# A mixture-of-experts block on one core: the gate/up passes of two column halves, taken in turn with a lag of four units

## The chip, the cores and the metric

One core of a Trainium2 chip runs the whole program. The metric is the device time of one execution in microseconds (us), the median of several executions. Engines: PE is TensorE, DVE is VectorE, ACT is ScalarE, POOL is GpSimd, SP is SyncE. SP computes nothing here; it issues the transfers (DMAs) from main memory, and sixteen DMA engines carry them out.

## The reference, cut to what matters

```python
h = rmsnorm(x)                                  # x: 512 tokens x 1024, float32
...                                             # gated DeltaNet heads and causal pooling, one output projection
x = x + mix @ w_out
logits = rmsnorm(x) @ w_router + b_router       # 32 experts, each token takes 4
for each expert e, over its tokens xb:
    gu   = xb @ w_gate_up[e] + b_gate_up[e]     # 1024 -> 2048: 1024 gate and 1024 up columns
    gate = min(gu[:, :1024], 7);  up = clip(gu[:, 1024:], -7, 7)
    act  = (up + 1) * gate * sigmoid(1.702 * gate)
    y    = act @ w_down[e] + b_down[e]          # 1024 -> 1024
out = rmsnorm(x + sum of the 4 weighted y of each token)
```

All weights are float32: 8 MB of gate/up and 4 MB of down weights for each expert, 403 MB in all, and each is read once.

## The kernel before

The first 300 us compute the attention part, the router and the tables of which token goes to which expert. The change is in what follows, the experts.

**Blocks.** The tokens of an expert are cut into blocks of 32 (`SLOTS`). `expert_block(g, e)` on PE does one block g of expert e: `gate_up_bias`, the gate/up products, `gather` and `numbers` (fetching the tokens of the next block), `down`. An expert with 3 blocks goes through its weights three times, from SBUF. The experts are visited in an order worked out on the chip, which puts a large and a small one in turn.

**Units and the ring.** A unit is 1 MB of weights: units 0 to 7 (`NGU`) of an expert are its gate/up rows, 128 input features each, units 8 to 11 are its down rows. SBUF holds a ring of 20 units (`RING`), so unit u of one expert is followed, in the same slot, by the unit that stands 20 later: units 0 to 3 make room for units 8 to 11 of the next expert visited, and units 4 to 11 for units 0 to 7 of the one after it.

**Loading.** SP runs `refill(e)` for each expert, in order of the units. For unit u it waits twice, then issues the load that takes the slot: for the semaphore `w_used`, which counts the units that PE is done with, to say that unit u was used in the last block of its expert; and for the load issued four before it to have landed (`AHEAD = 4`), so that at most four loads are under way.

```python
sp.wait_ge(w_used, used + (u + 1))
sp.wait_ge(slot_in[landed % RING], (landed // RING + 1) * 16)
load_unit(following[n // NU - e], n % NU, n % RING)
```

**Gate/up on PE.** The 2048 result columns are made in two halves of 1024, each of 4 x 128 gate and 4 x 128 up columns; half 0 accumulates in PSUM bank 0 and half 1 in bank 3 (`gu_bank`). One pass is one unit times one half: four matmuls (`Q = 4`, one for each group of 32 PSUM partitions), which the profile records as eight, since each float32 product takes two. Before the change PE makes the eight passes of half 0 over units 0 to 7, then the eight of half 1. Each pass first waits for its unit to have landed (`landed`). The end of half 0 is told by `gu_half`; each pass of half 1 adds one to `w_used`, so a unit is released by its pass of half 1.

**What reads the halves.** `swiglu_half(g, half)` on DVE (L1216 to L1224, with a sigmoid on ACT, L785) waits for `gu_half` (half 0) or for `w_used` to reach the eighth unit (half 1). `down` needs half 0's result for units 8 and 9 and half 1's for units 10 and 11. In the first block (g = 0) DVE also builds, between its two halves, the one-hot matrix `hot` for which PE's next `gather` waits.

Of the kernel before, what the change touches and what calls it, by code (L numbers as in the profile page):

```python
# [18 lines left out]
P = 128  # L19
# [13 lines left out]
SLOTS = 32  # L33
Q = P // SLOTS
# [10 lines left out]
NGU = KD  # L45
NU = KD + KD // 2
RING = 20
AHEAD = 4
EARLY = 2


def moe_block(nc, x, attn_norm_w, w_in, conv_w, a_log, dt_bias, dn_norm_w, pool_w, pool_scale, w_out,
# [3 lines left out]
    with ctx:  # L56
        def sb(name, shape, dt=F32):
            return ctx.enter_context(nc.sbuf_tensor(name, shape, dt))

        def sem(name):  # L60
            return ctx.enter_context(nc.semaphore(name))


        ring = sb("ring", [P, RING * UNIT])
        late = ring[:, EARLY * UNIT:]

# [130 lines left out]
        xgT = cat[:, 2304:2560]  # L197
# [8 lines left out]
        ps = ctx.enter_context(nc.psum_tensor("ps", [P, 8, 512], F32))  # L206

        def bank(b, a=None):
            v = ps[:, b, :]
            return v.rearrange("p (a b) -> p a b", a=a) if a else v  # L210

        def gu_bank(half):

            return (0, 3)[half]

        def quarter(v, q, half):

            return v.rearrange("p s (j r) -> p s j r", r=P)[:, :, 4 * half:4 * half + 4, SLOTS * q:SLOTS * (q + 1)]

        def bc(v, n, at):  # L220
# [34 lines left out]
        info_step, slot_ok, seld_ok, sel_step, hot_ok, gat_ps, idx_ps, gu_half, xgt_ok = [sem(n) for n in (  # L255
            "info_step", "slot_ok", "seld_ok", "sel_step", "hot_ok", "gat_ps", "idx_ps", "gu_half", "xgt_ok")]
        gub_used, w_used, gc_ok, uc_step, sg_ok, act_ok, actt_ok, dnb_used, ys_ok, scattered, rowi_ok = [sem(n) for n in (
            "gub_used", "w_used", "gc_ok", "uc_step", "sg_ok", "act_ok", "actt_ok", "dnb_used", "ys_ok",
            "scattered", "rowi_ok")]
# [28 lines left out]
        def slot_of(j, u):  # L288

            return (NU * j + u) % RING, (NU * j + u) // RING  # L290
# [21 lines left out]
        def group(a):  # L312
            return slice(NC // 2 * a, NC // 2 * (a + 1))
# [1032 lines left out]
        def _(pe):  # L1346
            mm, tr = nc.tensor.matmul, nc.tensor.transpose
            def x_transposed(b, k, to):

                return tr(bank(to)[:, b * P:(b + 1) * P], xs[:, b, k * P:(k + 1) * P], ident)  # L1350

            pe.wait_ge(const_ok, 3)
            for b in range(TB):
                pe.wait_ge(x_in[b], 16)
                for k in range(KD - 1):
                    last = x_transposed(b, k, k)
# [7 lines left out]
            for b in range(TB):  # L1364
                pe.wait_ge(xdiag_ok, b + 1)
                last = mm(bank(7)[:, b * P:(b + 1) * P], ones, xdiag[:, b, :], start=True, stop=True)
            last.then_inc(rrow_ps, 1)
            pe.wait_ge(hraw_ok, 1)
            for b in range(TB):
                last = x_transposed(b, KD - 1, 2)  # L1370
# [47 lines left out]
            def rows(hh):  # L1418
                return slice(CH * hh, CH * (hh + 1))

            def chunk_of(v, n, h):
                return v[:, h, CH * n:CH * (n + 1)]
# [173 lines left out]
            for n in range(NCH):  # L1596
                for hh in range(2):
                    last = mm(ps[rows(hh), 7, 4 * n:4 * n + 4], ba_part[:, CH * n:CH * (n + 1)], S4[:, hh:2 * H:2],
                              start=True, stop=True)
# [4 lines left out]
            for i, c in enumerate((causal, same, first, second)):  # L1604
                last = mm(ps[:, 7, 64 + i * NC:64 + (i + 1) * NC], c, gt[:, 8], start=True, stop=True)
# [3 lines left out]
            for a in range(2):  # L1609
                last = mm(bank(2 + a, 8), same, GUM[:, group(a)], start=True, stop=True)  # L1610
# [10 lines left out]
            for a in range(2):  # L1621
                last = mm(bank(2 + a, 8), later, BI[:, group(a)], start=True, stop=True)
# [21 lines left out]
            for n in range(NCH):  # L1644
                for hp in range(2):
                    for hh in range(2):
                        c = 2 * n + hp
                        last = mm(ps[rows(hh), 6, c:c + 1], chunk_of(sqq, n, 2 * hp + hh), ones[:, 0:1], start=True, stop=True)
# [86 lines left out]
            def counts_spread():  # L1735

                pe.wait_ge(ebc_ok, 1)
                for i in range(2):
                    last = mm(ps[:, 4, i * E:(i + 1) * E], pml[0:E, i, :], key[0:E, 1, :], start=True, stop=True)
                last.then_inc(tab_ps, 1)  # L1740
# [8 lines left out]
            def gather(count, free, hot=hot, landing=False):  # L1749

                pe.wait_ge(hot_ok, count)
                if free is not None:
                    pe.wait_ge(xgt_ok, free)
                for b in range(TB):
                    for n in range(3):
                        if landing:
                            pe.wait_ge(h2p_ok, 6 * b + 2 * n + 2)
                        for q in range(Q):
                            rows = h2p[n][:, b, :].rearrange("p (j r) -> p j r", r=P)[:, :, SLOTS * q:SLOTS * (q + 1)]
                            last = mm(ps[SLOTS * q:SLOTS * (q + 1), 2, 0:QD].rearrange("p (j i) -> p j i", i=SLOTS),  # L1760
                                      hot[:, b, 0, :], rows, start=b == 0 and n == 0, stop=b == TB - 1 and n == 2)
                last.then_inc(gat_ps, 1)

            def numbers(free, hot=hot, gie=gie):

                if free is not None:
                    pe.wait_ge(slot_ok, free)
                for b in range(TB):
                    last = mm(ps[:, 7, 0:6], hot[:, b].rearrange("p q s -> p (q s)"), gie[:, b], start=b == 0,
                              stop=b == TB - 1)  # L1770
                last.then_inc(idx_ps, 1)

            def landed(e, u):
                slot, turn = slot_of(e, u)
                pe.wait_ge(slot_in[slot], (turn + 1) * 16)
                return ring[:, slot * UNIT:(slot + 1) * UNIT].rearrange("p (s c) -> p s c", s=2)

            def gate_up_bias(g):

                bias = bias3[:, 0:2 * D].rearrange("p (s c) -> p s c", s=2)  # L1780
                pe.wait_ge(xgt_ok, g + 1)
                if not isinstance(g, int):
                    pe.wait_ge(actt_ok, 2 * g)
                for half in range(2):
                    for q in range(Q):
                        last = mm(ps[SLOTS * q:SLOTS * (q + 1), gu_bank(half), 0:2 * P].rearrange(  # L1786
                            "p (s j i) -> p s j i", s=2, j=4), selu[:, :], quarter(bias, q, half), start=True, stop=False)
                last.then_inc(gub_used, 1)

            def gate_up(e, half):  # L1790

                for u in range(NGU):
                    w = landed(e, u)
                    for q in range(Q):
                        last = mm(ps[SLOTS * q:SLOTS * (q + 1), gu_bank(half), 0:2 * P].rearrange(  # L1795
                            "p (s j i) -> p s j i", s=2, j=4), xgT[:, SLOTS * u:SLOTS * (u + 1)],
                            quarter(w, q, half), start=False, stop=u == NGU - 1)
                    if half:
                        last.then_inc(w_used, 1)
                    elif u == NGU - 1:  # L1800
                        last.then_inc(gu_half, 1)

            def down(g, e):

                pe.wait_ge(seld_ok, g + 1)
                if not isinstance(g, int):
                    pe.wait_ge(ys_ok, g)
                for q in range(Q):
                    last = mm(ps[SLOTS * q:SLOTS * (q + 1), 1, 0:QD], seld[:, :],
                              bias3[:, 2 * D + q * QD:2 * D + (q + 1) * QD], start=True, stop=False)  # L1810
                last.then_inc(dnb_used, 1)
                for u in range(NGU, NU):
                    w = landed(e, u)
                    pe.wait_ge(actt_ok, 2 * g + (1 if u < NGU + 2 else 2))
                    for i in range(2):
                        c = 2 * (u - NGU) + i
                        for q in range(Q):
                            last = mm(ps[SLOTS * q:SLOTS * (q + 1), 1, 0:QD],  # L1818
                                      actT[:, c // 4, SLOTS * (c % 4):SLOTS * (c % 4 + 1)],
                                      w[:, i, q * QD:(q + 1) * QD], start=False, stop=c == KD - 1)  # L1820
                    last.then_inc(w_used, 1)

            def expert_block(g, e):

                gate_up_bias(g)
                gate_up(e, 0)
                gate_up(e, 1)
                gather(g + 2, g + 1)
                numbers(g + 1)
                down(g, e)  # L1830
# [2 lines left out]
            pe.wait_ge(bias_home, 2 * 16)  # L1833
            pe.wait_ge(sel_step, 1)
            gate_up_bias(0)
            gate_up(0, 0)
            gate_up(0, 1)
            counts_spread()
            gather(2, 1)
            pe.wait_ge(gi_ok, 1)  # L1840
# [6 lines left out]
            with pe.Fori(1, blocks_first) as g:  # L1847
                expert_block(g, 0)
# [32 lines left out]
```

## Time and profile before

| | us |
|---|---|
| median of 3 runs (1340.79 to 1341.43) | 1340.98 |
| the profiled execution | 1337.52 |
| its span, first to last instruction | 1335.8 |
| PE busy | 1254.5 (94%) |
| DVE busy | 524.8 (39%) |
| ACT busy | 194.7 (15%) |

The profiled execution has 1.7 us around its span and lies 3.5 us below the median of the timed runs. The share of busy time is an average: in the part with the experts, from about 345 us to 1310 us, both PE and the DMA engines are busy almost throughout.

### The profile page before, as it was taken

The page shows a single profiled execution, that of the slowest core. Times are in us where ns is not written, and L with a number is a line of the kernel's source. Part 1 is how long each engine was busy: PE and PEld are TensorE (multiplying, and loading weights), DVE is VectorE, ACT ScalarE, POOL GpSimd, SP SyncE. Part 2 cuts the span into 40 slices and gives each one's busy share as a digit, 9 for nine tenths or more (in the row PEclk, how much of TensorE's full clock was granted, in tenths as well). Part 3 has the DMA queues.
Part 4 walks back from the last instruction along what each step waited for, and adds up shares of the span by engine and source line. Part 5 has one row for each costly group of instructions (what it writes and reads, how often), then busy time and mean ns, then how long its engine had stood idle before and what let it go on. Part 6 is the DMA issues. An engine that isn't in the chain of part 4 may idle for free.

```text
span 1335.8 us, 52693 instructions
## 1 busy us (share of the span) xinstructions
PE 1254.5 (94%) x21803; PEld 739.6 (55%) x21803; DVE 524.8 (39%) x1741; ACT 194.7 (15%) x444; POOL 163.1 (12%) x265
## 2 busy tenths in 40 slices
PE   7999999987998999999999999999999999988881
PEld 4546655444555656555655656555656556645551
DVE  5553223446332433433433433333433433422238
ACT  4421124231000000000000000000000000000002
POOL 4100420133100001000000110000100100100100
PEclk9999999998999999999999999999999999999996
DMA  7453141518799999999999999999999999999997
GB/s 237 142 189 110 33 174 60 193 53 331 306 418 417 410 402 416 409 416 404 416 405 417 405 418 404 418 401 418 410 415 405 405 417 410 416 418 417 418 421 273
DMA packets 96886, 455.70 MB, mean 341 GB/s; under 512 B 11057, under 2 KB 23018, under 8 KB 63498
## 3 DMA queue, kind: packets, MB, share of 16 engines
q1 hardware_dynamic: 92784, 445.69, 82.9%
q0 software_dynamic: 3888, 8.40, 1.7%
q8 instruction: 84, 1.38, 0.4%
q14 instruction: 24, 0.20, 0.0%
q10 hardware_dynamic: 106, 0.04, 0.0%
HBM read 432.53 MB, written 23.27 MB: 341 GB/s over the span
## 4 chain that ended last, share of the span: by engine, by line
DMA 55%; PE 40%; DVE 2%; issue 1%; SPq 1%; ACT 0%; POOL 0%; ACTq 0%; POOLq 0%; DVEq 0%
DMA ring<-in_w_gate_up_dram 33%; DMA ring<-in_w_down_dram 21%; PE ps L1795 12%; PE ps L1386 11%; PE ps L1818 4%; PE ps L1406 4%; PE ps L1760 2%; PE ps L1447 2%; PE ps L1440 1%; DMA x_rows_dram<-cat,rowi 1%; PE ps L1786 0%; DMA ring<-x_rows_dram 0%; SPq L347 0%; DVE ring L1341 0%; DMA ring<-in_ffn_norm_w_dram 0%
## 5 line engine op out<-in xcount | busy, mean ns | idle before, releaser
L1795 PE MATMUL ps<-ring,cat 128*32 128x256 f32 x9856 | 556.8, 384 | 19.3 <-DMA ring<-in_w_gate_up_dram 19.3
L1795 PEld LDWEIGHTS ps<-ring,cat 128*32 128x32 f32 x9856 | 305.0, 111 | 242.6 <-DMA ring<-in_w_gate_up_dram 24.1
L1818 PE MATMUL ps<-ring,cat 128*32 128x256 f32 x4928 | 283.5, 379 | 14.0 <-DMA ring<-in_w_down_dram 13.6
L1818 PEld LDWEIGHTS ps<-ring,cat 128*32 128x32 f32 x4928 | 146.3, 110 | 122.2 <-DMA ring<-in_w_down_dram 22.5
L1386 PE MATMUL ps<-hbuf,ring 128*128 128x512 f32 x320 | 145.9, 602 | 0.4 <-DVE hbuf L857 0.4
L1200 DVE TENSOR_REDUCE wslot<-ps 128x2 f32<-128x6 f32 x77 | 12.6, 164 | 325.7 <-ACT cat L790 324.5
L567 POOL DMA_INDIRECT pair_rows_dram<-cat,rowi x75 | 74.7, 996 | 481.4 <-ACT cat L790 481.4
L785 ACT ACTIVATE cat<-cat 128x128 f32<-128x128 f32 x154 | 47.7, 310 | 538.9 <-DVE cat L1216 538.9
L1760 PE MATMUL ps<-hbuf,cat 128*32 128x256 bf16 x2464 | 106.1, 273 | 0.0
L1216 DVE TENSOR_SCALAR cat<-ps 128x128 f32<-128x128 f32 x154 | 44.9, 291 | 150.8 <-PE ps L1795 148.4
L1386 PEld LDWEIGHTS ps<-hbuf,ring 128*128 128x128 f32 x320 | 58.4, 190 | 66.4 <-issue 64.8
L790 ACT ACTIVATE cat<-ps,wslot 128x256 f32<-128x256 f32 x77 | 36.5, 474 | 380.1 <-PE ps L1818 380.1
L1760 PE MATMUL ps<-aux,cat 128*32 128x256 bf16 x1232 | 88.0, 273 | 0.0
L1760 PEld LDWEIGHTS ps<-hbuf,cat 128*32 128x32 bf16 x2464 | 67.3, 97 | 15.6
L563 POOL TENSOR_TENSOR rowi<-rowj,qcol 128x1 int32<-128x1 int32 x77 | 14.8, 193 | 412.9 <-DMA pair_rows_dram<-cat,rowi 394.5
L1306 DVE COPY selu<-E 96x32 bf16 x76 | 13.5, 177 | 120.2 <-issue 120.2
L1406 PE MATMUL ps<-ring,cat 128*128 128x512 f32 x128 | 58.5, 600 | 2.3 <-DVE ring L1116 1.4
L1311 DVE TENSOR_TENSOR cat<-iotaf,rank 128x512 bf16 x76 | 52.6, 693 | 12.2 <-DVE gie L1307 12.2
L1224 DVE STREAM_TRANSPOSE cat<-cat 128x128 f32<-128x128 f32 x154 | 48.0, 311 | 5.2
L1220 DVE SCALAR_TENSOR_TENSOR cat<-cat 128x128 f32<-128x128 f32 x154 | 45.1, 293 | 5.3
L1223 DVE TENSOR_TENSOR cat<-cat 128x128 f32<-128x128 f32 x154 | 45.0, 292 | 5.4 <-DVE cat L1220 0.2
L1217 DVE TENSOR_SCALAR cat<-ps 128x128 f32<-128x128 f32 x154 | 43.2, 280 | 0.0
(322 smaller groups left out, 789.9 us busy)
## 6 DMA issues: line engine op xcount, KB each, us to landing
ring<-in_w_gate_up_dram SPq DMA_DIRECT2D x256, 1024.0 KB, 10.0
ring<-in_w_down_dram SPq DMA_DIRECT2D x128, 1024.0 KB, 10.0
ring<-in_w_in_dram SPq DMA_DIRECT2D x10, 1024.0 KB, 6.4
pair_rows_dram<-cat SPq DMA_DIRECT2D x4, 2048.0 KB, 11.1
ring<-pair_rows_dram SPq DMA_DIRECT2D x4, 2048.0 KB, 21.5
ring<-in_w_out_dram SPq DMA_DIRECT2D x1, 4096.0 KB, 12.8
ring<-in_x_dram SPq DMA_DIRECT2D x4, 512.0 KB, 5.1
x_rows_dram<-ring SPq DMA_DIRECT2D x2, 1024.0 KB, 10.8
```

The source lines that it names most:

```text
L567: G.indirect_dma_start(out=into, out_offset=bass.IndirectOffsetOnAxis(ap=rowi[:, 0:1], axis=0), in_=ys, in_offset=None, bounds_check=limit ...
L785: A(sg[:, half], gc[:, half], ACT.Sigmoid, scale=ALPHA).then_inc(sg_ok, 1)
L1216: V.tensor_scalar(gc[:, half], ps[:, b, 0:P], LIMIT, None, ALU.min).then_inc(gc_ok, 1)
L1220: step(V.scalar_tensor_tensor(out=uc[:, half], in0=uc[:, half], scalar=1.0, in1=gc[:, half], op0=ALU.add, op1=ALU.mult), uc_step, n * 2 + 2)
L1223: step(V.tensor_tensor(act_[:, half], uc[:, half], sg[:, half], ALU.mult), act_ok, n + 1)
L1224: V.transpose(actT[:, half], act_[:, half]).then_inc(actt_ok, 1)
L1311: step(V.tensor_tensor(hot[:, :, :, :], slots, mine, ALU.is_equal), hot_ok, count)
L1386: last = mm(bank(m % 2), win[:, piece % 3, k, m % 2 * P:(m % 2 + 1) * P], hT[:, k, :], start=k == 0, stop=k == KD - 1)
L1406: last = mm(bank(n % 2), catT[:, k, b * P:(b + 1) * P], wout[:, k, 512 * half:512 * (half + 1)], start=i == 0, stop=i == KD - 1)
L1760: last = mm(ps[SLOTS * q:SLOTS * (q + 1), 2, 0:QD].rearrange("p (j i) -> p j i", i=SLOTS), hot[:, b, 0, :], rows, start=b == 0 and n == 0, ...
L1795: last = mm(ps[SLOTS * q:SLOTS * (q + 1), gu_bank(half), 0:2 * P].rearrange("p (s j i) -> p s j i", s=2, j=4), xgT[:, SLOTS * u:SLOTS * (u ...
L1818: last = mm(ps[SLOTS * q:SLOTS * (q + 1), 1, 0:QD], actT[:, c // 4, SLOTS * (c % 4):SLOTS * (c % 4 + 1)], w[:, i, q * QD:(q + 1) * QD], st ...
```

## The change

`gate_up(e, half)` becomes `gate_up_unit(e, u, half)`, one pass, and `gate_up(e)`, which takes the passes in turn: half 1 of a unit follows four units behind half 0 (`LAG = 4`). With h0 and h1 for the halves the sixteen passes are now

```
h0: 0 1 2 3 4   5   6   7
h1:           0   1   2   3 4 5 6 7
```

read from left to right. The number of matmuls, waits and semaphore increments is the same; half 0 ends with the 11th pass where it ended with the 8th, half 1 with the 16th as before.

```diff
+LAG = 4
...
-            def gate_up(e, half):
-
-                for u in range(NGU):
-                    w = landed(e, u)
-                    for q in range(Q):
-                        last = mm(ps[SLOTS * q:SLOTS * (q + 1), gu_bank(half), 0:2 * P].rearrange(
-                            "p (s j i) -> p s j i", s=2, j=4), xgT[:, SLOTS * u:SLOTS * (u + 1)],
-                            quarter(w, q, half), start=False, stop=u == NGU - 1)
-                    if half:
-                        last.then_inc(w_used, 1)
-                    elif u == NGU - 1:
-                        last.then_inc(gu_half, 1)
+            def gate_up_unit(e, u, half):
+
+                w = landed(e, u)
+                for q in range(Q):
+                    last = mm(ps[SLOTS * q:SLOTS * (q + 1), gu_bank(half), 0:2 * P].rearrange(
+                        "p (s j i) -> p s j i", s=2, j=4), xgT[:, SLOTS * u:SLOTS * (u + 1)],
+                        quarter(w, q, half), start=False, stop=u == NGU - 1)
+                if half:
+                    last.then_inc(w_used, 1)
+                elif u == NGU - 1:
+                    last.then_inc(gu_half, 1)
+
+            def gate_up(e):
+
+                for u in range(NGU + LAG):
+                    if u < NGU:
+                        gate_up_unit(e, u, 0)
+                    if u >= LAG:
+                        gate_up_unit(e, u - LAG, 1)
...
-                gate_up(e, 0)
-                gate_up(e, 1)
+                gate_up(e)
...
-            gate_up(0, 0)
-            gate_up(0, 1)
+            gate_up(0)
```

## Rows read from the trace of the kernel before

**Rows 1.** The page: GB/s that the DMA engines moved, in 40 slices of the span.
```profile
GB/s 237 142 189 110 33 174 60 193 53 331 306 418 417 410 402 416 409 416 404 416 405 417 405 418 404 418 401 418 410 415 405 405 417 410 416 418 417 418 421 273
```

**Rows 2.** The page: the chain that ended last, shares of the span by engine.
```profile
DMA 55%; PE 40%; DVE 2%; issue 1%; SPq 1%; ACT 0%; POOL 0%; ACTq 0%; POOLq 0%; DVEq 0%
```

**Rows 3.** PE's waits: 482.6 to 1110 us, then 1110 to 1300 us; total, times, longest.
```profile
PE ps L1818 <- DMA ring<-in_w_down_dram: 9.7, 10, 1.3
...
PE ps L1795 <- DMA ring<-in_w_gate_up_dram: 15.6, 8, 2.8
```

**Rows 4.** SyncE's waits for PE's gate/up: whole span, then 682 to 694 us.
```profile
SPq L347 <- PE ps L1795: 68.4, 14, 12.0
...
SPq L347 <- PE ps L1795: 5.2, 2, 4.8
```

**Rows 5.** The chain between 600 and 660 us: start, length, what.
```profile
606.81 1.07 PE ps L1818 x16
...
608.10 6.91 PE ps L1795 x128
...
620.41 6.95 PE ps L1795 x121
```

**Rows 6.** SyncE's queue, 612 to 634 us: two issues, one wait, us to landing.
```profile
617.19 0.33 SPq L347 DMA_DIRECT2D ring<-in_w_gate_up_dram  x1
...
624.50 0.39 SPq L347 DMA_DIRECT2D ring<-in_w_down_dram  x1
...
SPq L347 <- PE ps L1795: 4.8, 1, 4.8
...
ring<-in_w_gate_up_dram SPq DMA_DIRECT2D x5, 1024.0 KB, 10.1
```

**Rows 7.** Long windows: busy times, then PEclk, DMA share and GB/s.
```profile
346.00:435.00 89.00, 83.79 (x1700) 50.00 (x1696) 29.69 (x117) 7.09 (x20) 8.15 (x13) 0.98 1.02 418
...
483.00:1110.00 627.00, 617.16 (x12800) 374.41 (x12796) 232.16 (x900) 54.41 (x150) 59.09 (x100) 1.00 1.01 411
1140.00:1295.00 155.00, 138.12 (x2696) 81.71 (x2684) 48.20 (x187) 11.24 (x31) 12.13 (x21) 0.96 1.02 418
```

**Rows 8.** Windows of 1 us and, at another late load, of 5 us.
```profile
624.00:625.00 1.00, 1.00 (x28) 0.52 (x24) 0.93 (x4) 0.31 (x1) 0.00 (x0) 1.00 0.74 303
625.00:626.00 1.00, 1.00 (x24) 0.59 (x20) 0.78 (x3) 0.00 (x0) 0.00 (x0) 1.00 0.48 131
626.00:627.00 1.00, 1.00 (x28) 0.55 (x20) 0.00 (x0) 0.00 (x0) 0.00 (x0) 1.00 0.80 320
...
875.00:880.00 5.00, 5.00 (x120) 3.15 (x112) 3.15 (x10) 0.62 (x2) 0.18 (x1) 1.00 0.84 293
```

**Rows 9.** The start of refilling: windows, then the chain's piece on PE.
```profile
336.00:341.00 5.00, 5.00 (x104) 2.85 (x97) 0.55 (x4) 0.47 (x1) 1.01 (x1) 1.00 0.00 0
...
343.00:344.00 1.00, 1.00 (x24) 0.60 (x20) 0.84 (x3) 0.06 (x1) 0.00 (x0) 1.00 0.03 8
344.00:345.00 1.00, 1.00 (x28) 0.53 (x20) 0.00 (x0) 0.00 (x0) 0.00 (x0) 1.00 0.75 111
...
338.43 3.94 PE ps L1795 x72
```

**Rows 10.** The timeline of one block: PE's gate/up, then DVE.
```profile
594.18 7.08 PE L1795 MATMUL ps<-ring,cat 128*32 128x256 f32 x128
...
598.34 0.29 DVE L1216 TENSOR_SCALAR cat<-ps 128x128 f32<-128x128 f32 x1
...
599.51 0.31 DVE L1224 STREAM_TRANSPOSE cat<-cat 128x128 f32<-128x128 f32 x1
...
601.33 0.29 DVE L1216 TENSOR_SCALAR cat<-ps 128x128 f32<-128x128 f32 x1 [1.51 <-PE ps L1795]
```

**Rows 11.** The first block: the chain's piece on PE, and a window in it.
```profile
310.16 8.06 PE ps L1795 x124
...
310.00:311.00 1.00, 1.00 (x16) 0.54 (x12) 0.86 (x5) 0.00 (x0) 0.86 (x3) 0.50 0.95 385
```

## The prediction

> **What bounds the kernel now.** I read the page first. From the eleventh slice on the DMA engines move about 400 to 420 GB/s [rows 1], and the chain that ended last is 55% DMA and 40% PE [rows 2]: weights arrive at the rate of the engines, and now and then PE decides. The windows say how close the two are. In the 627 us from 483 to 1110 PE is busy for 617 at the full granted clock, and the engines move 411 GB/s; in stretches before and after it they move 418 [rows 7]. So in the long middle part the transfers run some 1.7% below what they reach elsewhere, and PE has under 2% to spare.
>
> PE's waits say where its spare time lies. Between 482.6 and 1110 it waits ten times, 9.7 us in all, always for a unit of down weights; after 1110 it waits for gate/up weights, 15.6 us in eight waits [rows 3]. The chain shows one such place: a last quarter of down products at 606.81, just after its unit landed, then PE without a gap, a block every 620.41 - 608.10 = 12.31 us, until a release at the end of the piece passes the chain to the DMA queue [rows 5]. Ten waits in 627 us make a period of 62.7 us; (627 - 9.7) / 12.31 = 50 blocks, so five blocks, 61.55 us, and about one wait of 0.97 in each period. I read a period as two experts, of three and two blocks.
>
> SyncE's queue says what the engines lose. It waits for PE's gate/up 14 times, 68.4 us: one wait of 12.0 and, as the second row shows, one short one of 5.2 - 4.8 = 0.4; the other twelve are (68.4 - 12.4) / 12 = 4.7 each [rows 4]. Take the one at 624.50. The load before it was issued at 617.19 and takes 10.1 us to land, so to 627.3. When SyncE at last may issue, after 4.8 us of waiting, 2.8 us of work are left under way, where four loads of 1 MB at 411 GB/s would be about 10 [rows 6, 7]. And the engines do run short: their share is 0.74, 0.48 and 0.80 in the three us from 624 [rows 8].
>
> **First release, at the start.** Blocks 0 to 2 belong to the first expert. Until its last block releases unit 0, nothing more may be loaded: the engines stand still from 336 to 341, and still move nearly nothing in 343 to 344 [rows 9]. The chain's piece of 3.94 us, 72 products, is nine passes (eight products each), so the release is unit 0's pass of half 1, the ninth. One pass is 6.91 / 16 = 0.432 us [rows 5]. After the change that pass is the sixth. Three passes are 1.30 us, and data start 1.30 us earlier. Units 1 and 2 come two passes and one earlier and unit 3 no earlier; that costs nothing, because a unit takes about 2.5 us to move (1.05 MB at 418 GB/s) and a pass 0.43. Nothing else is needed for these loads, so this term is **1.30 us**, and since weights bind behind it, it carries to the end.
>
> **The twelve late releases.** Each is again the release of unit 0 in a block that decides, and comes 1.30 us earlier. What is that worth? From above: the middle part moved 411 GB/s where 418 is reached, (1 - 411/418) x 627 = 10.5 us in ten periods, 1.05 each; and the three windows from 624 lack 0.26 + 0.52 + 0.20 = 0.98 us. The 5 us around another late load, the thinnest of the twelve, moved 293 GB/s: (1 - 293/418) x 5 = 1.5 us [rows 7, 8]. PE allows no more than its wait, 0.97 per period [rows 3]. From below: zero, if the 2.8 us left under way already cover the start of the next load. How much comes back? A load issued into an empty queue at about 342.4 to 343 (the chain's piece ends at 342.37) moves almost nothing before 344 and three quarters of a window in 344 to 345 [rows 9], so data follow a release by about 1.3 to 1.9 us. At 624.50 data therefore return at about 626, as the rows show; 1.30 us earlier they would return at about 624.7, when only a part of the 0.26 of the first window is lost. I take **0.70 us** of the 0.97 to 1.05, near the upper end, since the dip stands plainly beside the late issue; the rest I leave to uneven arrivals, now that PE's spare time would be used up but for 0.27 per period. Twelve times 0.70 is 8.4 us.
>
> On this step the Trainium skill, page "DMA: Bandwidth & Descriptors", section "Anatomy of one DMA — SWDGE (gpsimd) path", gives a transfer a fixed 2.0 us, whatever its size. By that an issue with 2.8 us left under way loses nothing, and the sum would be the first term alone; the windows at 624 say otherwise, and the case is kept as the first rival below.
>
> **Waiting for weights in gate/up.** Where PE waits for a gate/up unit (after 1110, [rows 3]) units 5 to 7 are asked for one to three passes later, and after the last lands six passes remain, not nine. I cost this at nothing: four down units still have to land behind it, and the transfers set the end there, at 418 GB/s [rows 7].
>
> **Half 0 ends three passes later.** Its DVE work moves 1.30 us back. Today it starts at 598.34, 4.16 us after the block's gate/up began at 594.18, and lasts to 599.82, so 1.48; half 1's starts at 601.33, after 7.15 [rows 10]. Half 0's last matmul was due after 8 passes, 3.46; after 11 it is 4.75, and with the 0.24 that half 1 shows between its last pass (6.91) and DVE's start (7.15), DVE would begin at 4.99 and end at 6.47: 0.68 before half 1 arrives. So it costs nothing, covered by the last five passes of half 1; without that cover whatever exceeds 0.68 would fall on `down`. In block 0 DVE also has to make `hot` in that gap; the block is the slow one, 8.06 us [rows 11], and I allow 0.1 at most, within the rounding.
>
> **The passes themselves** are the same matmuls, now with the bank changing at every pass; no row shows that pattern. From below nothing; from above the nearest row is block 0's, 8.06 for the same products at a granted clock that starts at 0.50, so 1.2 GHz [rows 11]: 1.15 more per block. I take nothing, because the chain's other pieces change bank where half 0 meets half 1 and pass that place without a gap [rows 5].
>
> **Sum.** 1.30 + 8.4 = 9.7 us off the profiled execution's 1337.5 gives 1327.8. The timed median stands 3.5 above it, and the same 9.7 off 1340.98 gives **1331.3 us**.
>
> **Rivals.** *The queue was deep enough.* Only the start is gained, 1339.7; or the twelve give back a little, 0.2 each, 1337.3. For it: at each late release a load is still under way, and the share of DMA time in the middle part, 1.01, is nearly the 1.02 of the quiet stretches [rows 7]. Against it: the thin windows [rows 8]. *PE takes over.* If all of 1.05 came back, PE's 0.97 would end it: 1.30 + 12 x 0.97 = 12.9, 1328.1; that is my lower end. *The passes get slower*, the other side: at every pass PE turns to another bank, and with it loses time or its clock. It decides from 0.97 / 5 = 0.19 us per block, 2.8% of 6.91, for then PE's spare time is gone; at 0.3 per block the twelve periods lose (1.5 - 0.97) x 12 = 6.4 and the first term does not cover it: 1346; at block 0's 1.15 they lose 57: 1397. Against it: PE's clock stands at 1.00 over the middle part [rows 7], and its work stays as dense as it was. On this side stands the Trainium skill, page "TensorE: Matmul & The Clock Gate", section "A second HAM failure mode: psum-queue depth-cycling": a kernel that cycled through PSUM banks let PE idle briefly between groups and its clock swing. No row here shows such idling.
>
> **How the numbers follow.** A difference under 0.2%, 2.7 us, can't be told from none. My forecast, with 0.5 to 0.97 recovered per late release, has 0.70 (1328 to 1334). The first rival has 0.22, spread from 1334 to 1340, of which 0.14 lies above 1338.3 and so within 0.2%. The slower passes have 0.08. That gives faster 0.78, same 0.14, slower 0.08. The range goes from PE's limit, 1328.1, to the first release alone, 1339.7, and leaves out the slow passes and a little at each end.
>
> **What would show it.** Right: SyncE's wait at the first release shorter by 1.3, from 12.0, and the twelve from 4.7 to about 3.4; the middle part at 415 to 418 GB/s with PE's waits there down to some 2 or 3 us in all; its end earlier by 8. Wrong: the middle part still at 411 with shorter waits on SyncE's side (the first rival), or gate/up pieces longer than 6.91 us in the chain (slow passes), or DVE's half 0 running into half 1. The prediction fails if the thin windows come from something other than the late issue, such as uneven DMA engines.

## The result, and the profile after

The changed kernel takes 1332.81 us (median of six runs, 1330.89 to 1335.6) against 1340.88 for six runs of the kernel before on the same chip. The ratio is 0.9948 with an interval of 0.9937 to 0.996, so by the ratio 7.0 us are gained (5.4 to 8.4). The forecast was 9.7 us, 1331.3: the direction and the place were right, and the size came out a quarter to a third smaller. The profiled execution of after took 1332.13 us, its span 1330.4.

The page of after, GB/s in 40 slices and the shares of the chain that ended last:
```profile
GB/s 227 143 188 124 33 155 52 204 47 324 321 418 417 416 412 410 411 416 413 416 413 416 413 417 414 419 410 418 413 412 416 412 417 416 417 417 418 418 419 260
...
DMA 52%; PE 43%; DVE 2%; issue 1%; SPq 1%; POOL 0%; ACT 0%; ACTq 0%; POOLq 0%; DVEq 0%
```
The slices that stood at 401 to 405 in [rows 1] now stand at 410 to 414, and PE has taken three points of the chain from DMA [rows 2]. The long windows of after (the columns of [rows 7]) give it in one line each:
```profile
346.00:435.00 89.00, 83.67 (x1728) 50.34 (x1724) 30.19 (x119) 7.34 (x20) 8.10 (x13) 1.00 1.02 418
483.00:1110.00 627.00, 622.83 (x12908) 376.90 (x12904) 234.79 (x911) 55.22 (x152) 60.62 (x101) 1.00 1.01 414
1140.00:1295.00 155.00, 133.09 (x2665) 78.55 (x2660) 48.00 (x187) 11.41 (x31) 13.35 (x21) 0.99 1.02 417
```
Of the three only the middle part gained, from 411 to 414 GB/s, which is (1 - 411/414) x 627 = 4.5 us, or 0.45 in each of ten periods; the view rounds GB/s to whole numbers, which alone can move this by up to 1.5 us. PE's waits, from 475 to 1104 us and then from 1104 to 1300:
```profile
PE ps L1826 <- DMA ring<-in_w_down_dram: 5.3, 9, 1.2
...
PE ps L1795 <- DMA ring<-in_w_gate_up_dram: 11.0, 8, 2.1
```
In the middle part they fell from 9.7 us [rows 3] (10.1 in the kernel before from 475 to 1104) to 5.3: 4.4 to 4.8 us, about the same amount read from the other side. SyncE's waits for PE's gate/up, over the span and then from 612 to 634 us:
```profile
SPq L348 <- PE ps L1795: 56.7, 22, 11.8
...
SPq L348 <- PE ps L1795: 3.8, 2, 3.6
```
The wait at the late load costed in the prediction fell from 4.8 us [rows 4, 6] to 3.6, so the release does come 1.2 us earlier. What lies behind it, as the timeline of SyncE's queue shows, and two 1-us windows of after:
```profile
613.57 2.93 SPq L348 DMA_DIRECT2D ring<-in_w_gate_up_dram  x2
622.27 4.56 SPq L348 DMA_DIRECT2D ring<-in_w_down_dram  x4
```
```profile
623.00:624.00 1.00, 1.00 (x28) 0.54 (x20) 0.29 (x1) 0.00 (x0) 0.00 (x0) 1.00 0.97 311
624.00:625.00 1.00, 1.00 (x24) 0.54 (x20) 0.70 (x3) 0.31 (x1) 0.00 (x0) 1.00 0.87 332
```
The load before the late one was issued at 613.57 + 2.93 - 0.33 = 616.17; with the 10.1 us to landing of [rows 6] some 4.0 us are left under way at 622.27, where it was 2.8. The dip is now two windows of 311 and 332 GB/s, (107 + 86) / 418 = 0.46 us, where the three of [rows 8] lacked (115 + 287 + 98) / 418 = 1.2. It is shorter, not gone.

The first release, in the chain of after (start, length):
```profile
311.09 8.15 PE ps L1795 x124
...
339.50 2.76 PE ps L1795 x46
```
The third block's piece up to the release is 2.76 us instead of 3.94 [rows 9]: 1.18 earlier, seen from that block's start. In this one execution the first block began 0.93 later than in the other (311.09 against 310.16, [rows 11]), which hides it on the clock of the span, and in SyncE's longest wait, the one for this release: 11.8 us against 12.0. Passes and DVE, in the chain from 600 to 660 us and in the timeline of the block whose gate/up starts at 326.98:
```profile
607.06 6.91 PE ps L1795 x128
...
619.36 6.91 PE ps L1795 x128
```
```profile
332.06 0.29 DVE L1217 TENSOR_SCALAR cat<-ps 128x128 f32<-128x128 f32 x1 [0.57 <-PE ps L1795]
...
333.43 0.31 DVE L1225 STREAM_TRANSPOSE cat<-cat 128x128 f32<-128x128 f32 x1
...
334.15 0.29 DVE L1217 TENSOR_SCALAR cat<-ps 128x128 f32<-128x128 f32 x1 [0.41 <-PE ps L1795]
```
A block's gate/up is still 6.91 us and the blocks still follow at 12.30 [rows 5]. Half 0 reaches DVE 5.08 us after the start and is done at 6.76; half 1 comes at 7.17, so 0.41 us are left (0.61 in a later block, whose gate/up starts at 643.80).

### The profile page after: what moved, and what is told of

Its sections match the earlier page's. It is cut to its first block, busy times and chain, and to the rows that moved or that the text cites. A ratio compares the mean times of both kernels' runs of the same rounds, so it can differ in the third digit from the quotient of the medians.

```text
span 1330.4 us, 52693 instructions
## 1 busy us (share of the span) xinstructions
PE 1250.5 (94%) x21803; PEld 738.3 (55%) x21803; DVE 526.5 (40%) x1741; ACT 194.6 (15%) x444; POOL 164.6 (12%) x265
## 4 chain that ended last, share of the span: by engine, by line
DMA 52%; PE 43%; DVE 2%; issue 1%; SPq 1%; POOL 0%; ACT 0%; ACTq 0%; POOLq 0%; DVEq 0%
DMA ring<-in_w_gate_up_dram 31%; DMA ring<-in_w_down_dram 18%; PE ps L1795 13%; PE ps L1387 11%; PE ps L1826 6%; PE ps L1407 4%; PE ps L1761 2%; PE ps L1448 2%; DMA x_rows_dram<-cat,rowi 1%; PE ps L1441 1%; PE ps L1787 0%; DMA ring<-x_rows_dram 0%; SPq L348 0%; DVE ring L1342 0%; DMA ring<-in_ffn_norm_w_dram 0%
## 5 line engine op out<-in xcount | busy, mean ns | idle before, releaser
L1761 PEld LDWEIGHTS ps<-hbuf,cat 128*32 128x32 bf16 x2464 | 67.4, 97 | 15.7
```

## The experiments

The theory (A in the expectations; what is D and E here is E in the expectation of before_ahead6 and D in that of lag0_short): the time comes from the moment at which unit 0 of a block is released, and from nothing else in the new order. The rivals: the new order itself does it, or takes something back through the bank that changes at every pass; the first release alone does it; PE has become the bound and stops the gain (C); and, for what is still missing behind the change, four loads under way are too few (D) or the transfers give no more there (E). All ratios are to runs of the kernel before on the same chip.

**Order without the earlier release** (late_release): the passes run in the changed order, but the releases are told at the 9th to 16th pass, as before the change.
```diff
+                    before_last = last if q else None
...
-                if half:
-                    last.then_inc(w_used, 1)
-                elif u == NGU - 1:
+                ends = not half and u == NGU - 1
+                if at >= NGU:
+                    (before_last if ends else last).then_inc(w_used, 1)
+                if ends:
...
```
Here `at` counts the sixteen passes from 0, and `before_last` is the product before a pass's last one.

> The changed order of passes, but each unit is told as free at the old place (units 0 to 7 with the 9th to 16th pass). Theory A, the time of the release is what counts: the gain goes; ratio to the kernel before 0.999 to 1.001, SyncE's first wait for PE at 12 us and the twelve later ones back near 4.7, the middle part (483 to 1110 us) back at 411 GB/s. Theory B, the order counts by itself (PE asks for units 5 to 7 later and has six passes left after the last lands, not nine): the gain stays, ratio near 0.995, PE's waits as in the changed kernel. If turning to another bank at every pass costs anything, this run is slower than the kernel before and its gate/up pieces are longer than 6.91 us.

Measured: 0.9999 (0.999 to 1.0008). Its middle window and SyncE's waits:
```profile
483.00:1110.00 627.00, 616.02 (x12772) 372.81 (x12764) 231.68 (x896) 54.48 (x149) 59.83 (x100) 1.00 1.01 410
...
SPq L348 <- PE ps L1796: 71.2, 14, 13.1
```
With the old release times the new order gives nothing and costs nothing: 410 GB/s, and 14 waits of 71.2 us, as in [rows 4]. That the bank changes at each pass is free here.

**The release moved by degrees** (lag6, lag2, lag0): one number.
```diff
-LAG = 4
+LAG = 6        # lag6; 2 in lag2, 0 in lag0
```
Unit 0 is released by the 8th, 4th and 2nd pass: 0.43, 2.16 and 3.02 us earlier than before the change, at 0.432 a pass.

> Lag of six units: unit 0 is released by the 8th pass, one pass (0.43 us) earlier than before, where the changed kernel has three. Theory A: late releases waited for about 4.3 us each, a third of the gain, 2 to 4 us: ratio 0.997 to 0.9985. Theory B (order): units 6 and 7 are asked for one and two passes... half 0 ends with the 9th pass; eight passes left after the last unit lands: a quarter of the gain or less, 0.998 to 1.000, with no change of the queue's waits beyond 0.4. By only a threshold (the queue must not run below some 3 us of work) nothing comes back at the twelve: 0.9995.

> Lag of two units: unit 0 is released by the 4th pass, five passes (2.16 us) earlier than before. Theory A: the twelve waits at about 2.6 us, with 5 us of work under way at each; the middle part at 416 to 418 GB/s; if the DMA engines are the bound, ratio 0.992 to 0.993 (1330 to 1331 us). If PE is the bound by now (five blocks of 12.3 us in a period against 61.7 of transfers) nothing more than the changed kernel's gain, ratio 0.994 to 0.996, with PE's waits in the middle part under 3 us. Half 0 ends with the 13th pass; DVE's half 0 would end some 0.2 us after half 1 arrives, which has 1.7 us before PE asks for it.

> No lag: both halves of a unit one after the other; unit 0 is released by the 2nd pass, seven passes (3.02 us) earlier than before. Theory A with the DMA engines as bound: as the lag of two or up to 1 us better, ratio 0.991 to 0.993, the twelve waits at about 1.7 us. PE as bound: 0.994 to 0.996. A rival that ends the other way: half 0 ends with the 15th pass, so the two halves' work on DVE stands one behind the other, 3 us after the 15th pass; where that makes PE wait for the second half's result in the down products (more than about 0.3 us per block) it is slower than the lag of two, by 5 us or more.

Measured: lag6 0.9976 (0.9967 to 0.9985), lag2 0.994 (0.9926 to 0.9953), lag0 0.9949 (0.9935 to 0.9963). The middle window of lag0 (lag2's shows 415 GB/s too, and lag6's 412), and one of PE's waits in lag0, in the first block:
```profile
483.00:1110.00 627.00, 622.93 (x12928) 375.74 (x12920) 228.02 (x907) 55.17 (x151) 61.07 (x101) 1.00 1.02 415
...
PE ps L1761 <- DVE cat L1269: 1.5, 1, 1.5
```
Release earlier by 0, 0.43, 1.30, 2.16 and 3.02 us gives 0.1, 3.2, 7.0, 8.0 and 6.8 us. The gain follows the release and then levels off; lag2 can't be told from the changed kernel, and none of the other lags is plainly better. Both lag2 and lag0 came out where the expectations had put PE as the bound (0.994 to 0.996), and not at 0.991 to 0.993; whether PE is the bound is tested below. At a lag of none half 0 and half 1 reach DVE back to back. In the middle part this costs nothing that can be seen (PE waits 4.1 us there, all for weights). In the first block it does: there DVE makes `hot` only after half 0's work, and PE's gather waits 1.5 us for it (0.6 in lag2, not at all in the changed kernel). So of the 1.72 us by which the first release should come earlier than at a lag of four, most is lost again before it.

**The start alone** (first_only): the lag holds only in the blocks of the first expert.
```diff
-                for u in range(NGU + LAG):
+                lag = LAG if e == 0 else NGU
+                for u in range(NGU + lag):
```


> The changed order (lag of four) in the blocks of the first expert alone, the old order in all others. Theory A (the twelve late releases carry most, the first one 1.2 to 1.3 us): ratio 0.9985 to 0.9995. Rival (the start carries the gain, through weights that land earlier from then on): 0.995 to 0.997.

Measured: 0.9993 (0.9983 to 1.0003), and the middle part at 411 GB/s. SyncE's waits, the longest being the one at the start (12.0 in [rows 4]):
```profile
SPq L348 <- PE ps L1795: 68.6, 14, 10.6
```
The start is worth about 1 us, which the interval can't tell from none (2.3 gained to 0.4 lost), and doesn't carry the result.

**Is PE the bound?** (lag0_short, before_short): the third bf16 part of the gathered tokens is left out, so PE has less work; once at a lag of none, once in the kernel before.
```diff
-                    for n in range(3):
+                    for n in range(3 if landing else 2):
...
```


> No lag, and the fetching of the next block's tokens leaves out the third of the three bf16 parts of the tokens: 16 of 48 matmuls less per block, about 0.44 us, 2.2 us less PE work in five blocks; the tokens are rounded so. Theory C (with the earlier release PE has become the bound of the middle part, which is why the lags of two and of none bring no more): the middle part goes to 417 or 418 GB/s and the time falls by another 3 to 6 us against no lag alone, ratio 0.990 to 0.993. Rival D (the transfers still bind, by uneven DMA engines or other traffic): no better than no lag alone, 0.994 to 0.996.

> The kernel before, with the third part of the tokens left out in the same way. No other change. Theory A: a late release comes after two full blocks, so 0.87 us earlier, two thirds of what the lag of four gives at the twelve: ratio 0.995 to 0.998, SyncE's waits at about 3.8 us. If PE's work were worth nothing in the kernel before (the transfers bind, whenever their slots come free): 0.999 to 1.001.

Measured: lag0_short 0.9941 (0.9922 to 0.996). Its middle window and PE's waits there:
```profile
483.00:1110.00 627.00, 612.02 (x12112) 376.77 (x12108) 228.04 (x907) 55.14 (x151) 60.98 (x101) 1.00 1.01 415
...
PE ps L1826 <- DMA ring<-in_w_down_dram: 15.7, 15, 1.4
```
PE is busy 10.9 us less than at a lag of none (612.02 against 622.93) and waits 15.7 us, and the engines still move 415 GB/s. PE's limit isn't what stops the gain in the middle part; theory C falls.

before_short was a miss: 1.0004 (0.9994 to 1.0014), with 411 GB/s. I had expected that less work ahead of the release would bring it forward. Only one shortened gather, 0.44 us less, lies between PE's wait and the release, not two, and in three places of the twelve the shorter work made it come later. The chain at one of them, and a window:
```profile
856.21 1.93 PE ps L1818 x16
858.14 0.43 PE ps L1786 x8
858.57 7.33 PE ps L1795 x128
```
```profile
856.00:859.00 3.00, 2.79 (x32) 1.50 (x36) 0.06 (x1) 0.47 (x1) 0.00 (x0) 0.50 1.00 418
```
PE now waited 22.8 us for down weights from 475 to 1104 us instead of 10.1, and behind one of these waits the granted clock was 0.50, the lower of its two levels, 1.2 GHz. The same pieces that take 1.07, 0.22 and 6.91 us in [rows 5] took 1.93, 0.43 and 7.33, so this release came 1.5 us later, against 0.44 saved. PE's waits from 475 to 1104 us, and SyncE's for PE's gate/up from 614 to 630 and from 870 to 882:
```profile
PE ps L1818 <- DMA ring<-in_w_down_dram: 22.8, 20, 1.8
...
SPq L347 <- PE ps L1795: 4.4, 1, 4.4
...
SPq L347 <- PE ps L1795: 5.9, 1, 5.9
```
Two effects come near to cancelling. At nine late loads SyncE's longest wait is 4.4 us or less, some 0.4 less than before, and ten us around them lack 0.23 us less each than in the kernel before, about as much as lag6 gains there for a release 0.43 us earlier; at the other three (behind 856, 982 and 1108) SyncE waits 5.9 to 6.2 us, and they lack 0.92 more each. Read so, the run agrees with the theory, though its time alone does not show it.

**Is the limit of loads under way the cause?** Six loads instead of four, in the kernel before and at three lags.
```diff
-AHEAD = 4
+AHEAD = 6
```


> The kernel before with six loads under way at most, not four. Theory A: the queue is short at the twelve places because the slots come free late, and a longer limit frees none: 0.998 to 1.002, the thin windows stay. Rival E (four under way are too few, and the thin windows are single DMA engines that run ahead and find nothing to do): 0.993 to 0.996 and the middle part above 414 GB/s.

> The changed kernel with six loads allowed under way instead of four; nothing else. Theory D (the middle part stays at 414 to 415 GB/s instead of the 418 of the long windows because the sixteen DMA engines finish the loads unevenly and four loads are not always enough work for all of them): a buffer has to be free for the limit to matter; at a lag of four the late slots still hold twelve issues back, so little of it shows: ratio 0.993 to 0.995, 414 to 415 GB/s. Theory E (415 is what the transfers of the middle part give, whatever lies in the queue): 0.994 to 0.9955 and 414 GB/s, no different from the changed kernel at 0.9948.

> Lag of two units (unit 0 released by the fourth pass) and six loads under way. Theory D: with the slots free 2.16 us earlier the fifth and sixth load can be issued, and the middle part comes to 416 to 418 GB/s: 3 to 6 us less than the lag of two with four loads (0.994), so 0.990 to 0.992. Theory E: 0.993 to 0.995 and 415 GB/s, the same as the lag of two with four.

> Lag of none (unit 0 released by the second pass) and six loads under way, the most that the order and the buffers allow here. Theory D: 0.990 to 0.992 and 417 to 418 GB/s in the middle part. Theory E: 0.994 to 0.996 and 415 GB/s, as with four loads (0.9949); then what lies in the queue has stopped mattering, and the rest of the gap to 418 belongs to the transfers of that part themselves.

Measured: before_ahead6 1.0 (0.9988 to 1.0013) and 411 GB/s; SyncE comes to its slots sooner and waits there 165.0 us instead of 68.4. lag4_ahead6 0.9949 (0.9936 to 0.9961), lag2_ahead6 0.9942 (0.993 to 0.9954), lag0_ahead6 0.9953 (0.9939 to 0.9967), with 413, 415 and 415 GB/s: each as with four loads. SyncE's waits for PE's gate/up in before_ahead6, and in lag2_ahead6 the last load ahead of a late one, the late one, and the time to landing:
```profile
SPq L347 <- PE ps L1795: 165.0, 27, 13.0
...
611.88 0.33 SPq L348 DMA_DIRECT2D ring<-in_w_gate_up_dram  x1
...
622.40 2.87 SPq L348 DMA_DIRECT2D ring<-in_w_down_dram  x4
...
ring<-in_w_gate_up_dram SPq DMA_DIRECT2D x5, 1024.0 KB, 15.0
```
A higher limit changes nothing, in either order, so the limit is not the cause. It doesn't put more under way at a late load either: here 611.88 + 15.0 - 622.40 = 4.5 us are left, and 4.8 in lag2 with four loads, because the slot still comes free only with PE's release. So D falls as far as the limit goes. Whether more work under way at a late load would help is not shown by these runs; nor is E, that the transfers give no more there whatever lies in the queue.

**Where the rest of the loss lies.** Ten us around each of five late loads in a row, kernel before, after, and lag0 (last columns: granted clock, DMA share, GB/s):
```profile
494.00:504.00 10.00, 10.00 (x220) 6.18 (x216) 4.64 (x18) 1.09 (x3) 1.17 (x2) 1.00 0.91 365
558.00:568.00 10.00, 10.00 (x216) 6.08 (x212) 4.64 (x18) 0.62 (x2) 1.17 (x2) 1.00 0.97 385
620.00:630.00 10.00, 10.00 (x220) 6.18 (x216) 4.64 (x18) 1.09 (x3) 1.17 (x2) 1.00 0.91 366
682.00:692.00 10.00, 10.00 (x220) 6.14 (x216) 4.64 (x18) 1.09 (x3) 1.17 (x2) 1.00 0.96 366
744.00:754.00 10.00, 10.00 (x220) 6.10 (x212) 3.83 (x16) 1.09 (x3) 1.17 (x2) 1.00 0.93 372
```
```profile
494.00:504.00 10.00, 10.00 (x220) 6.13 (x216) 4.65 (x18) 1.09 (x3) 1.17 (x2) 1.00 0.94 374
558.00:568.00 10.00, 10.00 (x216) 6.03 (x212) 4.64 (x18) 0.62 (x2) 1.17 (x2) 1.00 0.98 391
620.00:630.00 10.00, 10.00 (x220) 6.03 (x212) 4.60 (x18) 0.62 (x2) 1.17 (x2) 1.00 1.00 398
682.00:692.00 10.00, 10.00 (x216) 6.08 (x212) 4.64 (x18) 0.63 (x3) 1.17 (x2) 1.00 1.00 394
744.00:754.00 10.00, 10.00 (x216) 6.05 (x212) 4.64 (x18) 0.76 (x3) 1.17 (x2) 1.00 0.99 393
```
```profile
494.00:504.00 10.00, 10.00 (x204) 5.74 (x199) 2.41 (x11) 0.65 (x2) 1.10 (x2) 1.00 1.01 401
558.00:568.00 10.00, 10.00 (x220) 6.17 (x216) 4.32 (x18) 1.09 (x3) 1.17 (x2) 1.00 1.02 410
620.00:630.00 10.00, 10.00 (x220) 6.07 (x213) 4.20 (x18) 1.09 (x3) 1.17 (x2) 1.00 0.99 401
682.00:692.00 10.00, 10.00 (x220) 6.02 (x212) 4.55 (x18) 1.09 (x3) 1.17 (x2) 1.00 1.02 413
744.00:754.00 10.00, 10.00 (x220) 6.16 (x216) 3.91 (x16) 1.09 (x3) 1.17 (x2) 1.00 0.99 390
```
Against 418 GB/s the five stretches lack 236, 140 and 75 GB/s in all, which is 1.13, 0.67 and 0.36 us each. Ten us around each of all twelve late loads, laid by each kernel's own issues, lack 536, 250 and 200, or 1.07, 0.50 and 0.40 us each (lag6: 0.83, lag2: 0.47; one execution of each). Between them nothing is lost in any of the three: after's row for such a stretch is this one, and before and lag0 read 418 there too.
```profile
568.00:620.00 52.00, 51.79 (x1076) 31.33 (x1072) 18.67 (x73) 4.84 (x13) 4.69 (x8) 1.00 1.02 418
```
So all of the loss sits at the late loads; of each the change takes 0.46 us by the five and 0.57 by the twelve, a lag of none 0.77 or 0.67, and 0.36 to 0.40 stay. They stay although the late load of lag0 finds more under way, as its timeline of SyncE's queue and a 1-us window show:
```profile
599.13 18.49 SPq L348 DMA_DIRECT2D ring<-in_w_gate_up_dram  x8
621.58 6.39 SPq L348 DMA_DIRECT2D ring<-in_w_down_dram  x4
```
```profile
623.00:624.00 1.00, 1.00 (x24) 0.52 (x20) 0.56 (x3) 0.00 (x0) 0.00 (x0) 1.00 0.79 274
```
The last load before was issued at 617.27, so with 10.1 us to landing 5.8 us are left at 621.58, and still a window of 274 GB/s follows. The packets that started from 623 to 624, and from 625 to 626, say a part of why:
```profile
DMA packets 45, 0.27 MB, mean 274 GB/s; under 512 B 8, under 2 KB 8, under 8 KB 15
...
DMA packets 91, 0.41 MB, mean 410 GB/s; under 512 B 2, under 2 KB 2, under 8 KB 80
```
A gate/up row is 8 KB and a down row 4 KB, each one packet. Packets of the late down loads already start in the first window (15 - 8 = 7), and 91 - 80 = 11 packets of the gate/up loads ahead of them still start two us later, while the DMA share in the thin window is 0.79. I read this so: the sixteen engines do not come to the end of a load together, and the 5.8 us are what the last of them has left, not what all have. The kernel before agrees: its share falls to 0.74 from 624 on [rows 8], 3.3 us before the last load under way would have landed, at 627.3. Idle engines are not all of it: in the dip of after the share is 0.97 and 0.87 at 311 and 332 GB/s. The loss falls as more is left (2.8, 4.0 and 5.8 us: 1.13, 0.67 and 0.36), so more work under way might take the rest too; no run here could put it there, and the rest of the cause is open.

## Why the prediction was right, and where it was off

**The bound, right.** Transfers set the time in the middle part, and still do with PE's work cut (lag0_short). The loss of 411 against 418 is at the late loads alone, as the prediction had it. Uneven engines, the way in which it said it could fail, play no part between them, where the stretches are at 418; at a late load they seem to have a part, by the packets of lag0. The late issue is needed all the same: the stretch from 568 to 620 holds a step from gate/up to down loads too, issued from 589 on in before and lag0, and loses nothing.

**First release, right:** predicted 1.30 us, 1.18 in the chain; first_only gives about 1 (0.9993), by itself not clear of none.

**Twelve late releases: right mechanism, mis-sized.** The waits shortened as said, 4.8 to 3.6 at the load shown. The term was 0.70 each; measured are 0.46 by the five stretches, 0.57 by all twelve, 0.45 by the middle window, 0.44 by PE's waits, and (7.0 - 1.18) / 12 = 0.48 by the times (0.35 to 0.60). The sum with 0.46 is 1.18 + 5.5 = 6.7 us, with 0.57 it is 8.0, against 7.0 measured (5.4 to 8.4). Three things in the step failed. It expected the dip to be all but closed once data return 1.30 us earlier; at that same late load 0.46 us of it stayed, at a DMA share of 0.97 and 0.87, so the engines were mostly occupied there and yet moved less, which the prediction had no term for. It costed all twelve by the late load at 624, and that one gave back the most: its stretch went from 366 to 398 GB/s, 0.77 us, while the one at 494 went from 365 to 374, 0.22. And the upper price of 1.05 took it that an early enough release brings the engines to 418; the runs level off at 415 and leave 0.36 at each late load. The five stretches of before show a loss of 1.13 each, no better a price; the share that comes back could only be had from the lag runs: 0.23 us for the first 0.43 of earliness ((3.2 - 0.43) / 12), about as much again for the next 0.87, and little beyond; the twelve stretches of each kernel say the same (0.24, 0.57, 0.60 and 0.67 us for the four releases).

**Waiting in gate/up, the passes and half 0, right at nothing.** Gate/up pieces stay at 6.91 us, late_release shows 0.9999 for the order alone, and half 0 ended 0.41 to 0.61 us before half 1 (0.68 was expected). In the first block the gather didn't wait for `hot`, as allowed for; lag0, where it waits 1.5 us, shows that this cover has an end.

**The signs it named.** The twelve waits came down as said (3.6 for 3.4 us). The middle part at 415 to 418 GB/s, with 2 or 3 us of PE's waits, did not come (414 and 5.3), which is the mis-sized term again; nor did SyncE's first wait shorten by 1.3 in this execution (11.8 from 12.0), for the later start told above.

**The rivals.** "The queue was deep enough" falls by the series of lags. The Trainium skill, page "DMA: Bandwidth & Descriptors", section "Anatomy of one DMA — SWDGE (gpsimd) path", gives a fixed cost of about 2.0 us per transfer, stated for transfers that GpSimd issues, where SyncE issues these; as an estimate by it, 2.8 us under way would have hidden the late issue. Here 2.8 us lost 1.13 each and 4.0 us still 0.67, so the measurement decides against using it so. "PE takes over" did not happen: PE still waits 5.3 us in the middle part, and cutting its work at a lag of none moved nothing. "The passes get slower" falls with late_release. The Trainium skill, page "TensorE: Matmul & The Clock Gate", section "A second HAM failure mode: psum-queue depth-cycling", describes a clock that swings when PE turns through banks and idles between; here PE turned at every pass without such idling, and the granted clock is 1.00 over the middle part.

## What to carry to other kernels

Where a load queue is kept full by buffers coming free, look at the order in which the last consumer releases them: a reorder that releases the first buffer sooner is worth at most what the thin windows behind the late issue show; here it cost nothing itself, as long as nobody waited for the half that now ends later. Price such a repeated stall over all of its places, not over the one that shows it best; here about half of the thin windows came back. A longer queue doesn't replace an earlier release when the slots, not the limit, are what the issuer waits for.

## What the hardware did that was not expected

Taking work off PE made three releases of twelve later: in before_short PE waited longer, its granted clock fell to its lower level, 0.50, behind the wait, and pieces of 1.07 and 6.91 us took 1.93 and 7.33. And a late load leaves a thin window even with some 5.8 us of work under way (274 GB/s in 623 to 624 of lag0), once per period and with no such window in the 52 us between; packets of the loads ahead of it still start two us after the first packets of the late one.
